# Issuing a layer's input-projection weight loads earlier in the program of a two-layer diffusion backbone

## Chip, cores, metric

One Trainium2 chip, eight cores, one program on all of them. Cores 0 to 3 compute one latent sequence each (2048 tokens), cores 4 to 7 eight context sequences of 256 tokens each; they share no data, only the memory. Time is the device time of the slowest core in microseconds; lower is better.

## What is computed

Each of two layers normalises its input with a modulated RMSNorm, feeds four token mixers from one combined input projection `w_in`, merges their outputs through sigmoid gates, and ends with a SwiGLU feed-forward part.

```python
def token_mixers(h, s0, rows, lb, p):
    z = h @ p["w_in"]
    a_val, a_gate, q, f_fw, f_bw, i_in, g_out, c_b, c_c, c_x, d_in, merge = jnp.split(z, offsets, axis=-1)
    u = a_val * jax.nn.sigmoid(a_gate)                                   # mixer A: conv, width 31
    u = along_grid(lambda t: depthwise_conv(t, p["conv_a_w"]), u, rows, vertical=False) + p["conv_a_b"]
    y_a = jax.nn.silu(layernorm(u, p["ln_a_g"], p["ln_a_b"])) @ p["w_out_a"]
    y_b, s_final = hgrn2_branch(q, f_fw, f_bw, i_in, g_out, s0, lb, ...) # mixer B: gated recurrence
    u = along_grid(lambda t: depthwise_conv(t, p["conv_c_w"]), c_c * c_x, rows, vertical=True)
    y_c = (c_b * u) @ p["w_out_c"]                                       # mixer C: conv, width 3
    u = along_grid(multiscale_pool, d_in, rows, vertical=True)           # mixer D: pooling
    ...
    return merged @ p["w_o"], s_final

def trunk_layer(x, mod, s0, rows, lb, p):
    h = rmsnorm(x, p["norm_mix_g"]) * (1 + sc_m) + sh_m
    mix, s_final = token_mixers(h, s0, rows, lb, p)
    x = x + g_m * mix
    h = rmsnorm(x, p["norm_ffn_g"]) * (1 + sc_f) + sh_f
    return x + g_f * swiglu(h, p["ffn_w13"], p["ffn_w2"]), s_final
```

D_MODEL is 1024; a column block of `w_in` that a mixer reads is 128, 256 or 512 columns wide.

## The kernel before

A core keeps its 2048 tokens in SBUF for the whole run, channels on partitions: `x` (fp32) and the normalised `h` (bf16), as 8 chunks of 128 channels by 4 groups of 512 tokens. A layer runs as a row of stages: norm (`rms_to_h`), B, A, C, D, merge, a second norm, and the FFN in two halves. The program begins with a prologue that loads `x` and computes four blocks of the modulation vector from `ada_w` (`mod_block`, matmuls at L505).

**Order and waits.** A small scheduler class (`Sched`) emits every instruction and tracks, per key, who last wrote and who reads; it puts semaphore waits ahead of an instruction for the ones it depends on. Each engine runs its own list in order. `op` (L107) emits a compute instruction, `dma` (L128) a DMA, whose issue stands at L142. `fence()` (L150) is called at the head of each stage, where SBUF tiles are reused:

```python
    def fence(self):
        toks = [(k, self.cnt[k], self.sem[k]) for k in ("pe", "dve", "act", "pool") if self.cnt[k] > 0]
        toks += [(("d", i), self.dcnt[i], self.dsems[i]) for i in range(len(self.dsems)) if self.dcnt[i] > 0]
        for e in ("pe", "dve", "act"):
            for t in toks:
                self._wait(e, t)
        self.fence_toks = toks
```

The operations of POOL and the DMAs on SP wait for the same list (`fence_toks`); a weight DMA on POOL does not, unless it is `scoped`.

**Weights.** All weights pass through three buffers of SBUF, `wp[0..2]`, each holding 4096 bf16 columns. `wload` (L416) takes the next one in rotation (skipping a pinned one) and issues one DMA on POOL's queue for each piece of its list; a DMA on POOL converts fp32 to bf16 on the way. A piece of `w_in` with 128 columns is 256 KB in SBUF. The only wait ahead of such an issue is for the matmuls that read the buffer's last contents, so POOL's list runs ahead of the other engines until it meets a buffer still in use, or one of POOL's own operations (in the norms).

**The layer's head.** At L612 a fence opens the layer, at L615 a second one precedes the norm (L616), at L622 a third precedes B. The norm squares `x` on ACT, POOL and DVE (L559, L562), sums over channels on PE (L564) and writes `h` on ACT and POOL (L592, L596).

**Mixer B** (L620 on) runs for two pairs of heads, p = 0 and 1. It first loads the start states, `s0t`, with eight small DMAs on SP, and copies them to bf16 on ACT (`s0b`, L649). For each p it loads two lists (L656, L657): wA with q, f_fw and f_bw, and wBb with i and g, that is five pieces, of which v_tm needs wBb. v_tm (L667) is computed in four groups of 32 matmuls, in two rotating PSUM banks, each group evacuated by ACT (L672). Then a pipeline of eight jobs follows (`prep`, `kv`, `sc`), whose projections are the matmuls at L685 (`zmm_g`); at the end wBb's second half is read once more for the output gate (L846 to L856).

**Mixers A, C, D** load their columns right behind their fences (L878, L942, L943, L995) and use `zmm` (L468). In A the conv runs as 31 taps on DVE for each half of the channels (L897, L903); in layer 0, 20 deferred blocks of the modulation vector are computed between the taps (`mod_step`, L902), each with a load of `ada_w`. A's buffer is pinned until L906.

**Merge and FFN** use `Stream`, which keeps up to three loads of the rotation ahead.

Of the kernel before, what the change touches and what calls it, by code (L numbers as in the profile page):

```python
# [336 lines left out]
def build_program(n_layers=L, taps=(), stop_after=None):  # L337
# [36 lines left out]
    def U(prefix):  # L374
        uid[0] += 1
        return f"{prefix}{uid[0]}"

    with ExitStack() as es0:
# [34 lines left out]

        wstate = {"i": 0, "pinned": set()}

        def wload(src_ap, nparts, shape_free, pin=False):  # L416
            i = wstate["i"]
            while i in wstate["pinned"]:
                i = (i + 1) % NWB
            wstate["i"] = (i + 1) % NWB  # L420
            if pin:
                wstate["pinned"].add(i)
            pieces = src_ap if isinstance(src_ap, list) else [src_ap]
            n = int(np.prod(shape_free))
            assert n * len(pieces) <= WB and len(pieces) <= 4
            keys = [("wp", i, k) for k in range(4)]
            for k, pc in enumerate(pieces):
                dst = wp[i][0:nparts, k * n:(k + 1) * n]
                if len(shape_free) == 2:
                    dst = dst.rearrange("p (a b) -> p a b", b=shape_free[1])  # L430
                wk_ = [keys[k]] + (keys[len(pieces):] if k == 0 else [])
                S.dma("pool", dst, pc, writes=wk_, dma_us=2.0 + nparts * n * 4 / 150e3)
            return wp[i], keys

        def wunpin():
            wstate["pinned"].clear()
# [172 lines left out]
        for l in range(n_layers if stop_after != "prep" else 0):  # L609
          try:  # L610
            with ExitStack() as esl:
                S.fence()  # L612
                ob_out = T(esl, U("ob_out"), [128, 2, NT], BF16)
                with ExitStack() as es:
                    S.fence()  # L615
                    rms_to_h(l, am[:, l, :], 0, es)  # L616
# [4 lines left out]
                with ExitStack() as es:  # L621
# [31 lines left out]
                    for p in range(2):  # L653
                        cols1 = [OFF["q"] + p * 128, OFF["f_fw"] + p * 128, OFF["f_bw"] + p * 128]
                        cols2 = [OFF["i"] + p * 128, OFF["g"] + p * 128]
                        wA, kA = wload([w_kc(w_in[l], c_, 128) for c_ in cols1], 128, (8, 128))  # L656
                        wBb, kB = wload([w_kc(w_in[l], c_, 128) for c_ in cols2], 128, (8, 128))  # L657
                        wq = lambda kc: (0 * 8 + kc) * 128
                        wf = [lambda kc: (1 * 8 + kc) * 128, lambda kc: (2 * 8 + kc) * 128]
                        wi = lambda kc: (0 * 8 + kc) * 128  # L660
                        wg = lambda kc: (1 * 8 + kc) * 128
                        for tq in range(4):
                            bank = zbank()
                            for ti in range(4):
# [173 lines left out]
                        for step in range(NJ + 1):  # L838
                            run_sched(S, prep(step + 1) if step + 1 < NJ else None,
                                      kv(step) if step < NJ else None,  # L840
                                      sc(step - 1) if step >= 1 else None)
                        for g in range(NG):
                            gs = slice(g * GT, (g + 1) * GT)
                            op("act", lambda e: e.activation(out=sqb[:], in_=o_acc[:, gs], func=AF.Square),
                               reads=[("o_acc", g, 0), ("o_acc", g, 1)], writes=["sqb"])
                            op("pe", lambda e: e.matmul(ps[5][:], lhsT=blk_bf, rhs=sqb[:], start=True, stop=True),  # L846
                               reads=["sqb", "cbf"], writes=[("ps", 5)])
                            op("act", lambda e: e.activation(out=f_t[:], in_=ps[5][:], func=AF.Sqrt, bias=epsD, scale=1.0 / 64),
                               reads=[("ps", 5), "mpk"], writes=["f_t"])
                            op("dve", lambda e: e.reciprocal(out=f_t[:], in_=f_t[:]), reads=["f_t"], writes=["f_t"])  # L850
                            bank = zbank()
                            zmm(bank, wBb, kB, wg, 128, g)
                            op("act", lambda e: e.activation(out=k_t[:], in_=ps[bank][:], func=AF.Silu), reads=[("ps", bank)], writes=["k_t"])
                            op("dve", lambda e: e.tensor_tensor(out=f_t[:], in0=f_t[:], in1=o_acc[:, gs], op=ALU.mult),
                               reads=["f_t", ("o_acc", g, 0), ("o_acc", g, 1)], writes=["f_t"])
                            op("dve", lambda e: e.scalar_tensor_tensor(out=ob_out[:, p, gs], in0=f_t[:], scalar=cp(f"hng{l}", p, 1), in1=k_t[:],  # L856
                                                                       op0=ALU.mult, op1=ALU.mult),
                               reads=["f_t", "k_t", "cpk"], writes=[("ob_out", p, g)])
# [8 lines left out]
                with ExitStack() as es:  # L867
# [7 lines left out]
                    var = T(es, U("var"), [128, GT])  # L875
                    tn = T(es, U("tn"), [128, GT])
                    op("dve", lambda e: e.memset(upad[:].rearrange("p a b -> p (a b)"), 0.0), writes=["upad"])
                    wt, wkey = wload(w_kc(w_in[l], 0, 512), 128, (8, 512), pin=True)  # L878
                    for ch in range(2):
                        for g in range(NG):  # L880
                            bank = zbank()
# [18 lines left out]
                        for k in range(1, 31):  # L900
                            if k % 3 == 0:
# [2 lines left out]
                                                                       in1=accv, op0=ALU.mult, op1=ALU.add),  # L904
                               reads=["upad", "cpk", ("acc", ch)], writes=[("acc", ch)])
                    wunpin()  # L906
                    for g in range(NG):
                        gs = slice(g * GT, (g + 1) * GT)
                        for ch in range(2):
                            op("act", lambda e: e.activation(out=accb[:], in_=acc[:, ch, gs], func=AF.Copy), reads=[("acc", ch)], writes=["accb"])  # L910
                            op("pe", lambda e: e.matmul(ps[4][:], lhsT=ones_bf, rhs=accb[:], start=(ch == 0), stop=(ch == 1)),  # L911
                               reads=["accb", "cbf"], writes=[("ps", 4)])
                            op("act", lambda e: e.activation(out=sq2[:], in_=acc[:, ch, gs], func=AF.Square), reads=[("acc", ch)], writes=["sq2"])
                            op("pe", lambda e: e.matmul(ps[5][:], lhsT=ones_bf, rhs=sq2[:], start=(ch == 0), stop=(ch == 1)),
                               reads=["sq2", "cbf"], writes=[("ps", 5)])
                        op("dve", lambda e: e.tensor_scalar(out=mean[:], in0=ps[4][:], scalar1=1.0 / 256, scalar2=0.0, op0=ALU.mult, op1=ALU.add),
                           reads=[("ps", 4)], writes=["mean"])
                        op("dve", lambda e: e.tensor_tensor(out=var[:], in0=mean[:], in1=mean[:], op=ALU.mult), reads=["mean"], writes=["var"])
                        op("dve", lambda e: e.scalar_tensor_tensor(out=var[:], in0=ps[5][:], scalar=1.0 / 256, in1=var[:],
                                                                   op0=ALU.mult, op1=ALU.subtract),  # L920
                           reads=[("ps", 5), "var"], writes=["var"])
                        op("act", lambda e: e.activation(out=var[:], in_=var[:], func=AF.Sqrt, bias=epsD, scale=1.0), reads=["var", "mpk"], writes=["var"])
                        op("dve", lambda e: e.reciprocal(out=var[:], in_=var[:]), reads=["var"], writes=["var"])
                        for ch in range(2):
                            op("dve", lambda e: e.tensor_tensor(out=tn[:], in0=acc[:, ch, gs], in1=mean[:], op=ALU.subtract),
                               reads=[("acc", ch), "mean"], writes=["tn"])
                            op("dve", lambda e: e.tensor_tensor(out=tn[:], in0=tn[:], in1=var[:], op=ALU.mult), reads=["tn", "var"], writes=["tn"])
                            op("act", lambda e: e.activation(out=ua_out[:, ch, gs], in_=tn[:], func=AF.Silu,
                                                             bias=cp(f"lab{l}", ch, 1), scale=cp(f"lag{l}", ch, 1)),
                               reads=["tn", "cpk"], writes=[("ua_out", ch, g)])  # L930
# [4 lines left out]
                with ExitStack() as es:  # L935
# [3 lines left out]
                    accc = T(es, U("accc"), [128, NT])  # L939
                    tmpc = T(es, U("tmpc"), [128, GT])  # L940
                    op("dve", lambda e: e.memset(ucp[:], 0.0), writes=["ucp"])
                    wt1, wk1 = wload(w_kc(w_in[l], OFF["c_b"], 512), 128, (8, 512))  # L942
                    wt2, wk2 = wload(w_kc(w_in[l], OFF["c_x"], 256), 128, (8, 256))  # L943
                    for ch in range(2):
                        for g in range(NG):
                            bank = zbank()
# [39 lines left out]
                with ExitStack() as es:  # L986
# [5 lines left out]
                    rr = T(es, U("rr"), [128, NT])  # L992
                    op("dve", lambda e: e.memset(ud[:], 0.0), writes=["ud"])
                    op("dve", lambda e: e.memset(wk[:], 0.0), writes=["wk"])
                    wt, wkey = wload(w_kc(w_in[l], OFF["d"], 256), 128, (8, 256))  # L995
                    for ch in range(2):
                        for g in range(NG):
                            bank = zbank()
# [230 lines left out]
```

How the kernel before makes its waits and increments, by code:

```python
    def _wait(self, e, tok):  # L46
        key, val, sem = tok
        if key == e and e == "pe":
            return
        if self.seen[e].get(key, 0) >= val:
            return
        self.engs[e].wait_ge(sem, val)
        self.nwaits += 1
        self.seen[e][key] = val
# [52 lines left out]
    def op(self, e, fn, reads=(), writes=(), expect=(), dur=None, aset=None):  # L107
        reads, writes = self._flat(reads), self._flat(writes)
        for (k_, t_) in expect:
            assert self.lastw.get(k_) == t_, f"emission-order violation on {k_}"
        t0 = self.est_start(e, reads, writes, aset)
        if e == "act" and aset is not None:
            self.actset = aset
        if e == "pool":
            for t in getattr(self, "fence_toks", []):
                self._wait(e, t)
        self._deps(e, reads, writes)
        inst = fn(self.engs[e])
        self.cnt[e] += 1
        self.ninst += 1
        inst.then_inc(self.sem[e], 1)
        tok = (e, self.cnt[e], self.sem[e])
        self.efree[e] = t0 + (dur if dur is not None else {"pe": 0.25, "act": 0.6, "dve": 0.65, "pool": 1.2}.get(e, 0.5))
        self.tfin[(e, self.cnt[e])] = self.efree[e]
        self._commit(tok, reads, writes)
        return tok
# [1 line left out]
    def dma(self, e, out, in_, reads=(), writes=(), scoped=False, dma_us=None):  # L128
# [11 lines left out]
        for tk in self._dep_toks(reads, writes):  # L140
            t0 = max(t0, self.tfin.get((tk[0], tk[1]), 0.0))
        self.engs[e].dma_start(out=out, in_=in_).then_inc(self.dsems[i], 16)
        self.ninst += 1
```

## Time and profile before

| | us |
|---|---|
| median of 2 runs (3728.53 to 3729.48) | 3729.0 |
| the profiled execution, device time | 3719.02 |
| its span, slowest core (core 3) | 3717.9 |
| spans of the eight cores | 3701.1 to 3717.9 |
| PE busy (share of the span) | 2409.2 (65%) |
| DVE busy | 1897.7 (51%) |
| ACT busy | 937.7 (25%) |
| POOL busy | 428.2 (12%) |

Times in all rows are microseconds from the start of the span of core 3. Engines: PE is TensorE's matmuls, PEld its weight loads, DVE VectorE, ACT ScalarE, POOL GpSimd, SPq the queue of SyncE. A DMA issue appears as an instruction of the engine that issues it, and its data lands later. "L468" is a line of the kernel. The first norm of layer 0 runs from 71 to 122, B from there to 573, A to 825; layer 1 begins at 1873.

### The profile page before, as it was taken

To read this page: it belongs to the slowest core of one execution; us is meant where nothing else is said; L and a number is where in the kernel's file an instruction comes from. 1 tells how busy PE (TensorE), PEld (TensorE's weight loads), DVE (VectorE), ACT (ScalarE), POOL (GpSimd) and SP (SyncE) were. 2 spreads that over 40 slices of the span, in tenths; PEclk is the share of its full clock that TensorE was granted. 3 is DMA by queue.
4 is the path that set the end of the run, shared out by engine and by line. 5 is a ranking of instruction groups with operands and counts; after the bars stand their busy time and mean duration, and the time that the engine had idled before them with its cause. 6 is when DMAs were issued, how large, how long until landed. Compare 5 with 4: busy or idle time off the path is not lost.

```text
span 3717.9 us, 39875 instructions; the slowest of 8 cores (3701.1 to 3717.9 us)
## 1 busy us (share of the span) xinstructions
PE 2409.2 (65%) x12304; PEld 1097.9 (30%) x12304; DVE 1897.7 (51%) x2625; ACT 937.7 (25%) x1689; POOL 428.2 (12%) x433
## 2 busy tenths in 40 slices
PE   1365653325199977999946565510427999699996
PEld 0233321102044423444423333200102444244442
DVE  1376667856555542222236667687583554322224
ACT  1454541030022221101035455201101221310112
POOL 2300000100111032001040000000002110410103
PEclk9966665557599978999966666655768999799997
DMA  6201007810244104424220000000005420242432
GB/s 149 25 4 19 4 15 102 118 19 0 23 44 41 27 1 40 47 31 40 32 25 4 9 14 15 7 6 0 0 0 53 42 36 4 29 43 35 40 43 91
DMA packets 274815, 118.65 MB, mean 32 GB/s; under 512 B 206640, under 2 KB 266288, under 8 KB 274608
## 3 DMA queue, kind: packets, MB, share of 16 engines
q0 software_dynamic: 253584, 95.80, 23.0%
q1 hardware_dynamic: 21024, 20.30, 2.0%
q8 instruction: 105, 1.72, 0.2%
q14 instruction: 102, 0.84, 0.1%
HBM read 201.36 MB, written 10.49 MB: 57 GB/s over the span
## 4 chain that ended last, share of the span: by engine, by line
PE 58%; DVE 23%; issue 7%; ACT 5%; DMA 4%; POOL 3%; DVEq 0%; ACTq 0%; POOLq 0%; SPq 0%
PE ps L468 33%; PE ps L1167 8%; DVE acc L903 6%; PE ps L685 4%; PE ps L1120 3%; PE ps L1083 2%; DVE khT L751 2%; DVE Sbuf L782 2%; DMA wp<-ada_w 2%; PE ps L756 1%; DMA wp<-w_in 1%; PE ps L824 1%; DVE f_t L850 1%; POOL h L596 1%; PE ps L818 1%
## 5 line engine op out<-in xcount | busy, mean ns | idle before, releaser
L468 PE MATMUL ps<-h,wp 128*128 128x512 bf16 x5760 | 1350.8, 391 | 302.8 <-DVE upad L886 73.7
L468 PEld LDWEIGHTS ps<-h,wp 128*128 128x128 bf16 x5760 | 569.2, 100 | 1029.0 <-issue 406.7
L1152 DVE TENSOR_TENSOR act<-ps,sil 128x512 bf16<-128x512 f32 x176 | 121.7, 692 | 516.6 <-PE ps L468 511.1
L1167 PE MATMUL ps<-act,wp 128*128 128x512 bf16 x1408 | 304.5, 379 | 0.0
L903 DVE SCALAR_TENSOR_TENSOR acc<-upad,cpk_sb,acc 128x2048 f32<-128x2048 f32 x120 | 282.1, 2351 | 11.3 <-DVE acc L903 0.5
L1149 ACT ACTIVATE sil<-ps 128x512 f32<-128x512 f32 x176 | 105.1, 597 | 646.9 <-PE ps L468 646.9
L1095 ACT ACTIVATE sg<-ps 128x512 f32<-128x512 f32 x256 | 152.8, 597 | 397.1 <-PE ps L468 373.1
L786 ACT ACTIVATE Sbf<-Sbuf 128x128 bf16<-128x128 f32 x512 | 155.9, 308 | 200.3 <-DVE Sbuf L782 170.6
L1170 DVE SCALAR_TENSOR_TENSOR x<-ps,mod,x 128x512 f32<-128x512 f32 x128 | 96.1, 751 | 207.7 <-PE ps L1167 207.7
L756 PE MATMUL ps<-v_tm,khT 128*128 128x128 bf16 x512 | 65.9, 271 | 202.0 <-DVE khT L751 202.0
L685 PE MATMUL ps<-h,wp 128*128 128x512 bf16 x512 | 177.7, 509 | 28.1 <-DVE qp L723 16.6
L782 DVE SCALAR_TENSOR_TENSOR Sbuf<-Sbuf,e_t,ps 128x128 f32<-128x128 f32 x448 | 153.8, 343 | 74.5 <-PE ps L756 36.8
L142 POOL DMA_DIRECT2D wp<-w_in x92 | 81.2, 908 | 948.4 <-PE ps L824 305.8
L1167 PEld LDWEIGHTS ps<-act,wp 128*128 128x128 bf16 x1408 | 137.7, 98 | 166.2
L142 POOL DMA_DIRECT2D wp<-ffn_w x104 | 94.2, 912 | 727.6 <-PE ps L468 534.8
L577 DVE TENSOR_TENSOR ntmp<-x,rstd 128x512 f32<-128x512 f32 x160 | 129.5, 872 | 73.8 <-ACT rstd L569 73.2
L564 PE MATMUL ps<-sq,cbf_sb 128*128 128x512 bf16 x160 | 79.7, 588 | 121.8 <-POOL sq L562 59.2
L1098 DVE TENSOR_TENSOR pr<-ps,sg 128x512 f32<-128x512 f32 x128 | 88.5, 692 | 136.5 <-PE ps L468 131.2
L562 POOL TENSOR_TENSOR sq<-x 128x512 bf16<-128x512 f32 x80 | 95.0, 1202 | 360.0 <-DVE x L1123 179.6
L505 PE MATMUL ps<-cs_bf,wp 128*128 128x1 bf16 x768 | 23.6, 165 | 171.1 <-DMA wp<-ada_w 147.7
L911 PE MATMUL ps<-accb,cbf_sb 128*128 128x512 bf16 x16 | 9.1, 571 | 180.1 <-ACT accb L910 180.1
L559 ACT ACTIVATE sq<-x 128x512 bf16<-128x512 f32 x60 | 35.5, 615 | 341.1 <-issue 334.3
(149 smaller groups left out, 2714.0 us busy)
## 6 DMA issues: line engine op xcount, KB each, us to landing
wp<-ada_w POOLq DMA_DIRECT2D x24, 1024.0 KB, 11.8
wp<-ffn_w POOLq DMA_DIRECT2D x88, 256.0 KB, 5.2
wp<-w_in POOLq DMA_DIRECT2D x84, 256.0 KB, 7.5
wp<-ffn_w POOLq DMA_DIRECT2D x16, 704.0 KB, 7.2
x<-xT SPq DMA_DIRECT2D x32, 256.0 KB, 21.5
yT<-ntmp SPq DMA_DIRECT2D x32, 256.0 KB, 2.7
wp<-w_in POOLq DMA_DIRECT2D x4, 1024.0 KB, 9.6
wp<-w_o POOLq DMA_DIRECT2D x4, 1024.0 KB, 8.5
```

The costliest lines, as they stand in the source:

```text
L142: self.engs[e].dma_start(out=out, in_=in_).then_inc(self.dsems[i], 16)
L468: op("pe", lambda e: e.matmul(ps[bank][0:M, :], lhsT=lhsT, rhs=h[:, kc, g * GT:(g + 1) * GT], start=(kc == 0), stop=(kc == KC - 1)), reads ...
L577: yield OP("dve", lambda e: e.tensor_tensor(out=tt[:], in0=x[:, kc, gs], in1=rt[:], op=ALU.mult), reads=[("x", kc, g), rt.name], writes=[t ...
L685: yield OP("pe", lambda e: e.matmul(ps[bank][:], lhsT=lhsT, rhs=h[:, kc, g * GT:(g + 1) * GT], start=(kc == 0), stop=(kc == KC - 1)), read ...
L782: yield OP("dve", lambda e: e.scalar_tensor_tensor(out=Sbuf[:, slot, :], in0=sp_ap, scalar=e1_t[:, dcol:dcol + 1], in1=ps[kvb][:, j * 128: ...
L786: tok_ = yield OP("act", lambda e: e.activation(out=Sbf[:, slot, :], in_=Sbuf[:, slot, :], func=AF.Copy), reads=[("Sbuf", slot)], writes=[ ...
L903: op("dve", lambda e: e.scalar_tensor_tensor(out=accv, in0=upad[:, :, k:k + 64], scalar=cp(f"caw{l}", ch * 31 + k, 1), in1=accv, op0=ALU.m ...
L1095: op("act", lambda e: e.activation(out=sgt_[:], in_=ps[gb][:], func=AF.Sigmoid), reads=[("ps", gb)], writes=[sgt_.name])
L1120: op("pe", lambda e: e.matmul(ps[bank][:], lhsT=wt[:, m * 512 + nn * 128:m * 512 + nn * 128 + 128], rhs=merged[:, m, gs], start=(m == 0), ...
L1149: op("act", lambda e: e.activation(out=st_[:], in_=ps[b1][:], func=AF.Silu), reads=[("ps", b1)], writes=[st_.name])
L1152: op("dve", lambda e: e.tensor_tensor(out=act[:, jj, gs], in0=ps[b2][:], in1=st_[:], op=ALU.mult), reads=[("ps", b2), st_.name], writes=[( ...
L1167: op("pe", lambda e: e.matmul(ps[bank][:], lhsT=wt[:, jj * 256 + nn * 128:jj * 256 + nn * 128 + 128], rhs=act[:, jj, gs], start=(jj == 0), ...
```

## The change

`wload` takes an optional buffer number. The loads for B of both pairs are issued between the layer's first and second fence, into buffers 0, 1 and 2: BA0 (wA of p=0, three pieces), BI (i and g of both p, four pieces) and BA1 (wA of p=1, three pieces). The loads of A, C and D are each moved up by a stage or part of one. What is computed stays the same.

```diff
-        def wload(src_ap, nparts, shape_free, pin=False):
-            i = wstate["i"]
+        def wload(src_ap, nparts, shape_free, pin=False, buf=None):
+            i = wstate["i"] if buf is None else buf
             while i in wstate["pinned"]:
+                assert buf is None
                 i = (i + 1) % NWB
             wstate["i"] = (i + 1) % NWB
@@ head of the layer
                 S.fence()
                 ob_out = T(esl, U("ob_out"), [128, 2, NT], BF16)
+                pre = {}
+                wcol = lambda nm, p_: w_kc(w_in[l], OFF[nm] + p_ * 128, 128)
+                pre["BA0"] = wload([wcol("q", 0), wcol("f_fw", 0), wcol("f_bw", 0)], 128, (8, 128), buf=0)
+                pre["BI"] = wload([wcol("i", 0), wcol("g", 0), wcol("i", 1), wcol("g", 1)], 128, (8, 128), buf=1)
+                pre["BA1"] = wload([wcol("q", 1), wcol("f_fw", 1), wcol("f_bw", 1)], 128, (8, 128), buf=2)
                 with ExitStack() as es:
                     S.fence()
                     rms_to_h(l, am[:, l, :], 0, es)
@@ mixer B, in the loop over p
-                        wA, kA = wload([w_kc(w_in[l], c_, 128) for c_ in cols1], 128, (8, 128))
-                        wBb, kB = wload([w_kc(w_in[l], c_, 128) for c_ in cols2], 128, (8, 128))
+                        wA, kA = pre["BA0"] if p == 0 else pre["BA1"]
+                        wBb, kB = pre["BI"]
...
-                        wi = lambda kc: (0 * 8 + kc) * 128
-                        wg = lambda kc: (1 * 8 + kc) * 128
+                        wi = lambda kc, p=p: ((2 * p) * 8 + kc) * 128
+                        wg = lambda kc, p=p: ((2 * p + 1) * 8 + kc) * 128
@@ mixer B, behind the eight jobs
+                        if p == 0:
+                            pre["A"] = wload(w_kc(w_in[l], 0, 512), 128, (8, 512), pin=True, buf=0)
@@ mixer A
-                    wt, wkey = wload(w_kc(w_in[l], 0, 512), 128, (8, 512), pin=True)
+                    wt, wkey = pre["A"]
...
                     wunpin()
+                    pre["C1"] = wload(w_kc(w_in[l], OFF["c_b"], 512), 128, (8, 512))
+                    pre["C2"] = wload(w_kc(w_in[l], OFF["c_x"], 256), 128, (8, 256))
@@ mixer C
-                    wt1, wk1 = wload(w_kc(w_in[l], OFF["c_b"], 512), 128, (8, 512))
-                    wt2, wk2 = wload(w_kc(w_in[l], OFF["c_x"], 256), 128, (8, 256))
+                    wt1, wk1 = pre["C1"]
+                    wt2, wk2 = pre["C2"]
+                    pre["D"] = wload(w_kc(w_in[l], OFF["d"], 256), 128, (8, 256))
@@ mixer D
-                    wt, wkey = wload(w_kc(w_in[l], OFF["d"], 256), 128, (8, 256))
+                    wt, wkey = pre["D"]
```

## Rows read from the trace of the kernel before

**Rows 1.** Chain of waits, layer 0's head: start us, us, what.
```profile
67.92 1.24 PE ps L505 x32
...
71.12 0.55 POOL sq L562
...
125.37 16.99 DMA wp<-w_in
```

**Rows 2.** Chain of waits, end of layer 0 and head of layer 1.
```profile
1795.74 75.99 PE ps L1167 x352
...
1873.39 0.96 POOL sq L562
...
1927.39 10.91 DMA wp<-w_in
```

**Rows 3.** Timeline of POOL, then DVE: start, us, engine, line, operation [idle before <-releaser].
```profile
289.99 1.76 POOL L142 DMA_DIRECT2D wp<-w_in  x2 [161.09 <-PE ps L818]
355.76 0.88 POOL L142 DMA_DIRECT2D wp<-w_in  x1 [64.02 <-PE ps L667]
...
567.55 0.87 POOL L142 DMA_DIRECT2D wp<-ada_w  x1 [65.14 <-PE ps L468]
...
599.68 0.15 DVE L509 TENSOR_TENSOR mod<-ps,cpk_sb 128x4 f32<-128x4 f32 x1
```

**Rows 4.** Timeline, head of mixer B in layer 0.
```profile
121.83 7.07 POOL L142 DMA_DIRECT2D wp<-w_in  x8
123.52 6.65 SPq L142 DMA_DIRECT2D s0t<-s  x8
141.88 0.63 ACT L649 ACTIVATE s0b<-s0t 128x512 bf16<-128x512 f32 x1 [20.93 <-DMA s0t<-s]
...
142.49 9.91 PE L667 MATMUL ps<-wp,h 128*128 128x128 bf16 x128 [32.14 <-DMA wp<-w_in]
...
148.92 0.60 ACT L672 ACTIVATE v_tm<-ps 128x512 bf16<-128x512 f32 x1 [2.17 <-PE ps L667]
150.71 0.60 ACT L672 ACTIVATE v_tm<-ps 128x512 bf16<-128x512 f32 x1 [1.19 <-PE ps L667]
...
152.23 1.89 PE L685 MATMUL ps<-h,wp 128*128 128x512 bf16 x8
```

**Rows 5.** Timeline of POOL, heads of the two merge stages.
```profile
1002.91 10.54 POOL L142 DMA_DIRECT2D wp<-w_in  x12
...
1035.48 0.71 POOL L142 DMA_DIRECT2D wsm<-w_out_b  x1 [21.34 <-DMA wsm<-w_out_a]
...
2805.54 10.54 POOL L142 DMA_DIRECT2D wp<-w_in  x12
...
2828.23 0.71 POOL L142 DMA_DIRECT2D wsm<-w_out_b  x1 [11.45 <-DMA wsm<-w_out_a]
```

**Rows 6.** Instructions on tile s0t: duration in ns min/median/max, first and last start.
```profile
L142 SPq DMA_DIRECT2D s0t<-s x16: 496/640/1377, 123.5 to 1931.5; - x16
```

**Rows 7.** DMA issues: tile, queue, count, KB each, median us to landing.
```profile
st<-Sbuf SPq DMA_DIRECT2D x128, 16.0 KB, 1.8
```

**Rows 8.** Timeline, head of mixer B in layer 1.
```profile
1925.62 6.57 SPq L142 DMA_DIRECT2D s0t<-s  x8
1938.18 0.63 ACT L649 ACTIVATE s0b<-s0t 128x512 bf16<-128x512 f32 x1 [15.21 <-DMA s0t<-s]
...
1947.92 1.89 PE L685 MATMUL ps<-h,wp 128*128 128x512 bf16 x8
```

**Rows 9.** Instructions on tile wp: ns min/median/max; landing of its DMAs.
```profile
L685 PE MATMUL ps<-h,wp x512: 376/590/634, 152.2 to 2302.3; 128*128 128x512 bf16 x171
...
DMA to landing us min/median/max: 4.3/6.8/52.8
```

**Rows 10.** The page, granted clock in 40 slices of 93 us, in tenths.
```profile
PEclk9966665557599978999966666655768999799997
```

**Rows 11.** The page, costliest groups: busy, mean ns | idle before.
```profile
L685 PE MATMUL ps<-h,wp 128*128 128x512 bf16 x512 | 177.7, 509 | 28.1 <-DVE qp L723 16.6
```

## The prediction

> **What bounds the kernel now.** I read the chain of waits first, because the change is about when loads are issued, and a load is worth something only where it stands on the chain. Look for stretches that the chain calls "DMA wp<-w_in". Ahead of mixer B there is one in each layer, 16.99 us in layer 0 [rows 1] and 10.91 us in layer 1 [rows 2]. Ahead of mixers A, C and D there is none. So of the prefetches in the diff only the first can find a gain, and the next views say why.
>
> The timeline of POOL shows how early the other loads go out already. POOL carries nothing in the mixers but these issues, so it runs ahead and waits only for a buffer. A's weights in layer 0 go out at 355.76, more than 200 us before DVE is among A's taps at 599.68, and p=1's second list (i, g) at 289.99 [rows 3]. Moving these calls up in the program moves nothing that anybody waits for.
>
> The timeline of B's head shows the 20 us that the change aims at: POOL issues eight pieces from 121.83 on (7.07 us), PE begins v_tm at 142.49, and the first forget-gate matmul (L685) follows at 152.23 [rows 4]. One more thing is to be seen there: ACT's s0b (L649) starts only at 141.88, when the eight small s0t loads have landed, and the four evacuations of v_tm (L672) stand behind it on ACT's queue.
>
> **The change part by part.** What decides is where the three calls stand: after the layer's first `S.fence()` and before the second, which comes just ahead of `rms_to_h`. `fence()` collects the count of every DMA semaphore issued so far, and PE, DVE and ACT wait for all of them; POOL's operations wait for the same list. So the norm, under which the loads were to hide, cannot begin until all ten pieces have landed. The load is not overlapped, it is moved in front of the norm, and ten pieces are waited for now where v_tm waited for five.
>
> When can these pieces go out? BA0 goes to buffer 0. In layer 0 the four ada_w blocks used buffers 0, 1, 2, 0, so BA0 waits for the last block, whose matmuls end at 67.92 + 1.24 = 69.16 [rows 1]; with half a microsecond for POOL's wait (an estimate, between nothing and the 1.96 us from there to the norm's first square) it goes out at 69.7. BI and BA1 stand behind it on POOL. For layer 1 I count the rotation through the changed layer 0: A pinned to 0, twenty ada_w loads alternating 1 and 2, then C1, C2, D to 0, 1, 2, ten loads of the merge stage, eleven and four of the FFN, twice. Both w2 streams then fill 0, 1, 2, 0, so buffer 0 is read by the last quarter of the FFN, which ends at 1795.74 + 75.99 = 1871.7 [rows 2]. Nothing is early here either: issue begins at 1872.2.
>
> How long do ten pieces take? The nearest rows are the bursts at the head of the merge stage, twelve pieces of the same form and one of 64 KB behind them, for which the next issue waits: 1002.91 to 1035.48 is 32.6 us in layer 0, and 2805.54 to 2828.23 is 22.7 us in layer 1 [rows 5]. Over 12.25 pieces that is 2.66 and 1.85 us each, so ten take 26.6 or 18.5. Layer 0 is also the slower one at the head of B (17.0 against 10.9 us on the chain), so I take 26.6 for layer 0, and the middle, 22.5, for layer 1.
>
> Cost, layer 0: 69.7 + 26.6 + 0.2 for the last waits is 96.5, where the norm's first square on POOL started at 71.12 [rows 1]: +25.4. Cost, layer 1: 1872.2 + 22.5 + 0.2 is 1894.9 against 1873.39 [rows 2]: +21.5. Together +46.9.
>
> The bursts of [rows 5] stretch by 1.85 to 2.66 us with each piece, though all are in flight at once. The Trainium skill, page "DMA: Bandwidth & Descriptors", section "Anatomy of one DMA", fits a POOL-issued DMA as about 2.0 us plus its bytes over 436 GB/s, an estimate of 2.6 us for a piece of 256 KB. By that the issuing alone would set the burst, the two costs would be about 10 us each, and the sum about -5 us; the bursts do not agree.
>
> Gain, layer 0: with the weights there, PE can begin v_tm at some 122.1. Its first two groups took 6.43 us (142.49 to 148.92) and need no evacuation, since two banks rotate; the third needs ACT, and ACT is held by s0b. So s0t is what is late next. SP issues it from 123.52 on [rows 4]. The eight issues took 6.65 us beside POOL's burst; at the shortest one, 496 ns [rows 6], they take 4.0; I take 5.3. Landing is 1.8 us by SP's other transfers of 16 KB [rows 7], since no w_in burst is in flight any more. That gives 130.6; with s0b's 0.63 and an evacuation's 0.60 it is 131.9; two groups at 1.79 (148.92 to 150.71) end at 135.5, and the first L685 starts at 135.6 in place of 152.23: -16.6.
>
> Gain, layer 1: SP starts at 1925.62 [rows 8], so s0t has landed at 1932.7 and the first evacuation is done at 1934.0. Two groups take 3.6 at the fast rate and 6.4 at that of the first two; with the middle, L685 starts at 1939.1 in place of 1947.92: -8.8. Together -25.4.
>
> The other edits at nothing: A's load goes out when p=0's first list has been read (289.99) instead of at 355.76; without the 200 us of cover it would cost a burst of some 10 us. The first ada_w load inside A now waits until p=1 has read BI out, so that it goes out at 567.55 together with the second [rows 3]; DVE takes up its result only at 599.68, 32 us later, where two loads of a megabyte are eight pieces by size, 21 us at most by the rate above. Without that cover the rest would stand between two taps. C1, C2 and D find the same free buffers as before.
>
> Sum: +46.9 - 25.4 = +21.5 us on the profiled span of 3717.9. That execution took 3719.0, ten less than the median of 3729.0; I carry the difference over to the median: 3729.0 + 21.5 = 3751 (rounded up).
>
> **The rivals.**
> (1) The loads hide after all: the fence does not hold the norm. The row for it is that POOL's issues take only 7.07 us for eight and the norm gives 50 us of cover; against it is the code of `fence()`. Only the gain would be left: 3729 - 25 = 3704.
> (2) The burst lands nearly as fast as it is issued. Ten issues at 0.884 (7.07 / 8) are 8.8, and the fastest landing of any weight DMA is 4.3 us [rows 9]: 13.1 per burst. The norms start 11.9 and 12.1 late, 24.0 - 25.4 = -1: 3728. The longer bursts of this trace speak against it. The page cited above speaks for it.
> (3) s0t takes the place of the weights entirely: it lands as late as before even without the burst beside it. Then s0b starts at 141.88 and 1938.18 [rows 4, 8], and L685 follows 4.9 to 6.4 us later, at 146.8 and 1944.4: gains of 5.4 and 3.5, sum +38: 3767. SP's issues end by 130.2, which speaks against it.
> (4) Slower by far: the later start leaves TensorE at its 1.2 GHz level through all of mixer B. L685 runs at 509 ns in the mean [rows 11] and at 634 in its slowest form [rows 9]: 512 times 125 ns is 64 us, of which the chain holds nine tenths (4.4% of the span of 177.7 us busy), 59. With +21.5 that is +80: 3809. It passes two per cent from some 53 us on, a mean over 620 ns. Against it: the granted clock is about 0.6 in nearly all slices of B in both layers [rows 10], though 0.9 stands at its head in layer 0 and 0.6 in layer 1.
>
> **How the numbers follow.** Forecast 0.78, rival 1 0.06, rival 2 0.08, rival 3 0.06, rival 4 0.02. The forecast's own range comes from the unknown prices. Low: 18.5 us for both bursts (costs 17.3 and 17.5) and s0t issued in 4.0 with fast groups (gains 17.9 and 11.6): +5, 3734. High: 26.6 in both (costs 25.4 and 25.6) with slow s0t issue and slow groups (gains 12.6 and 6.2): +32, 3761. Reaching to rival 3 above and a little below for the spread of runs gives 3732 to 3768, which leaves out rivals 1, 2 and 4, 0.16. Two per cent, 75 us, is about what a measurement of this kernel can tell from no change. Only rival 4 passes it, and I keep as little again for what I have not seen: slower 0.03, within 0.96, faster 0.01.
>
> **What would show it.** In the profile after: no squares (L562, L559) before about 96 in layer 0, with PE, DVE and ACT idle from 70 on while ten pieces land; the same for some 21 us after the FFN of layer 0. Then v_tm begins within 0.5 us of the norm's end, stops after two groups, and ACT's s0b ends that wait, not a w_in DMA. The heads of A, C and D keep their lengths. The prediction is wrong if the squares start at 71 (rival 1), if the idle stretch is some 13 us (rival 2), if s0b starts 20 us after the norm's end (rival 3), or if a head of A, C or D changes.

## The result: the load was moved in front of the norm, and 26 us were lost

The changed kernel takes 3753 us (median) where the kernel before takes 3728: a ratio of 1.007 (95% interval 1.0054 to 1.0085), or +26 us (+20 to +32). These and all ratios below leave out executions in which the cores of one die ran at a lower clock. The profiled execution took 3753.4 us with a span of 3752.2 on its slowest core, core 2.

The chain of waits of the changed kernel (start us, us, what) answers to [rows 1, 2]. Lines are those of the changed kernel: a square of the norm on POOL, L562 before, is L563; v_tm, L667 before, is L673; L685 is now L691.

```profile
70.03 1.24 PE ps L506 x32
71.80 0.86 POOL wp L142
79.59 17.63 DMA wp<-w_in
97.36 0.62 POOL sq L563
...
154.71 2.05 DMA s0t<-s
...
158.10 5.40 PE ps L673 x64
...
1904.06 13.02 DMA wp<-w_in
1917.40 0.60 POOL sq L563
```

The weight DMA is still on the chain in both layers, and it has changed places: before, it stood behind the norm and ahead of v_tm (125.37 and 1927.39); now it stands behind the prologue or the FFN and ahead of the norm. The norm's first square on POOL starts at 97.36 where it started at 71.12.

The timeline of layer 0's head (start us, busy us, engine, line, what; in brackets the idle time ahead of it on that engine and what ended it) answers to [rows 4].

```profile
71.80 8.74 POOL L142 DMA_DIRECT2D wp<-w_in  x10 [42.86 <-PE ps L506]
97.30 1.15 ACT L560 ACTIVATE sq<-x 128x512 bf16<-128x512 f32 x2 [90.76 <-DMA wp<-w_in]
97.36 4.48 POOL L563 TENSOR_TENSOR sq<-x 128x512 bf16<-128x512 f32 x4 [16.82 <-DMA wp<-w_in]
148.27 5.39 PE L673 MATMUL ps<-wp,h 128*128 128x128 bf16 x64 [11.68 <-POOL h L597]
150.25 5.06 SPq L142 DMA_DIRECT2D s0t<-s  x8
156.84 0.63 ACT L655 ACTIVATE s0b<-s0t 128x512 bf16<-128x512 f32 x1 [9.65 <-DMA s0t<-s]
157.37 1.06 ACT L678 ACTIVATE v_tm<-ps 128x512 bf16<-128x512 f32 x2
158.10 5.40 PE L673 MATMUL ps<-wp,h 128*128 128x128 bf16 x64 [4.43 <-ACT v_tm L678]
163.59 2.01 PE L691 MATMUL ps<-h,wp 128*128 128x512 bf16 x7
```

Ten issues take 8.74 us. The squares read `x`, not weights, and yet POOL waits 16.8 us more behind its issues for "DMA wp<-w_in", and ACT starts together with it. Behind the norm the change does what it is for: v_tm follows `h` without a weight to wait for. Then it stops after 64 matmuls, because ACT is held by s0b, and s0b by the small start-state loads. Layer 1 shows the same:

```profile
1896.26 8.75 POOL L142 DMA_DIRECT2D wp<-w_in  x10 [55.92 <-PE ps L1178]
1917.40 3.48 POOL L563 TENSOR_TENSOR sq<-x 128x512 bf16<-128x512 f32 x3 [12.39 <-DMA wp<-w_in]
1976.25 0.63 ACT L655 ACTIVATE s0b<-s0t 128x512 bf16<-128x512 f32 x1 [9.23 <-DMA s0t<-s]
1977.51 5.36 PE L673 MATMUL ps<-wp,h 128*128 128x128 bf16 x64 [4.26 <-ACT v_tm L678]
```

The stages, worked out from the traces as means over the eight cores (us). "Norm 0" is the time at which the first norm's first square starts on POOL; "head" runs from the norm's last `h` to the first L685 (L691); B goes from there to A, which is counted from its first memset on DVE, and A to C; "FFN 0" runs from the first SiLU on ACT (L1160) to layer 1's first square, so that layer 1's wait lies in it.

| kernel | norm 0 | head 0 | B 0 | A 0 | FFN 0 | head 1 | B 1 | A 1 | mean span |
|---|---|---|---|---|---|---|---|---|---|
| before | 71.7 | 28.7 | 423.3 | 252.2 | 454.7 | 22.1 | 424.8 | 250.7 | 3709.5 |
| after | 95.9 | 15.4 | 425.1 | 253.1 | 475.7 | 14.6 | 422.8 | 251.5 | 3738.3 |
| difference | +24.2 | -13.3 | +1.8 | +0.9 | +21.0 | -7.4 | -2.0 | +0.7 | +28.8 |

The stages left out moved by at most 1.1 us each, +2.9 in sum. Costs of 45.2 us stand against gains of 20.7, which leaves 24.5; all stages together give 28.8.

### The profile page after: what moved, and what is told of

The parts are those of the page before. It is cut to its first block, busy times and chain, and to the rows that moved or that the text cites. A ratio compares the mean times of both kernels' runs of the same rounds, so it can differ in the third digit from the quotient of the medians.

```text
span 3752.2 us, 39681 instructions; the slowest of 8 cores (3721.9 to 3752.2 us)
## 1 busy us (share of the span) xinstructions
PE 2403.6 (64%) x12106; PEld 1102.6 (29%) x12304; DVE 1897.1 (51%) x2625; ACT 936.9 (25%) x1689; POOL 428.2 (11%) x433
## 4 chain that ended last, share of the span: by engine, by line
PE 57%; DVE 23%; issue 8%; ACT 5%; DMA 4%; POOL 3%; DVEq 0%; SPq 0%; ACTq 0%; POOLq 0%; another core or an unknown queue 0%
PE ps L469 32%; PE ps L1178 8%; DVE acc L911 6%; PE ps L691 4%; PE ps L1131 3%; PE ps L1094 2%; DVE Sbuf L788 2%; DMA wp<-ada_w 2%; DVE khT L757 2%; DMA wp<-w_in 1%; PE ps L762 1%; PE ps L830 1%; PE ps L824 1%; ACT h L593 1%; POOL h L597 1%
## 5 line engine op out<-in xcount | busy, mean ns | idle before, releaser
L1178 PE MATMUL ps<-act,wp 128*128 128x512 bf16 x1380 | 303.1, 379 | 1.5
L1160 ACT ACTIVATE sil<-ps 128x512 f32<-128x512 f32 x176 | 105.1, 597 | 647.7 <-PE ps L469 647.7
L691 PE MATMUL ps<-h,wp 128*128 128x512 bf16 x484 | 176.9, 530 | 30.8 <-DVE qp L729 14.1
L1178 PEld LDWEIGHTS ps<-act,wp 128*128 128x128 bf16 x1408 | 137.8, 98 | 166.1
L563 POOL TENSOR_TENSOR sq<-x 128x512 bf16<-128x512 f32 x80 | 94.6, 1197 | 289.5 <-DVE x L1134 179.8
```

The lines of the kernel that those rows point to most:

```text
L691: yield OP("pe", lambda e: e.matmul(ps[bank][:], lhsT=lhsT, rhs=h[:, kc, g * GT:(g + 1) * GT], start=(kc == 0), stop=(kc == KC - 1)), read ...
L1160: op("act", lambda e: e.activation(out=st_[:], in_=ps[b1][:], func=AF.Silu), reads=[("ps", b1)], writes=[st_.name])
L1178: op("pe", lambda e: e.matmul(ps[bank][:], lhsT=wt[:, jj * 256 + nn * 128:jj * 256 + nn * 128 + 128], rhs=act[:, jj, gs], start=(jj == 0), ...
```

## The experiments

The theory is that the second fence counts the prefetches' semaphores and holds the norm until the last piece has landed, and that s0t is what is late next. Rivals are that the norm is held by POOL's issue list or by a late buffer rather than by the fence, and that the moved loads of A, C and D have a part in it. Each kernel is compared with the kernel before on the same chip; the table has the columns of the one above without A.

| kernel | ratio (95%) | norm 0 | head 0 | B 0 | FFN 0 | head 1 | B 1 | mean span |
|---|---|---|---|---|---|---|---|---|
| before | | 71.7 | 28.7 | 423.3 | 454.7 | 22.1 | 424.8 | 3709.5 |
| e1 | 1.0004 (0.9965 to 1.0043) | 78.9 | 16.1 | 421.6 | 462.6 | 14.1 | 426.4 | 3707.1 |
| e2 | 1.0066 (1.0040 to 1.0093) | 72.5 | 28.4 | 438.8 | 455.0 | 22.9 | 438.0 | 3741.6 |
| e3 | 1.0067 (1.0044 to 1.0090) | 97.0 | 16.1 | 421.4 | 476.2 | 14.7 | 424.1 | 3737.3 |
| e5 | 1.0012 (0.9992 to 1.0031) | 85.5 | 17.1 | 428.4 | 460.1 | 15.6 | 426.6 | 3717.5 |
| e6 | 1.0012 (1.0000 to 1.0024) | 91.6 | 15.7 | 422.2 | 461.8 | 14.9 | 424.5 | 3716.3 |
| e7 | 0.9965 (0.9949 to 0.9981) | 78.5 | 15.7 | 422.0 | 456.3 | 15.0 | 425.0 | 3700.9 |
| e8 | 0.9949 (0.9930 to 0.9969) | 78.1 | 11.2 | 422.7 | 456.4 | 11.6 | 423.5 | 3690.5 |
| e9 | 1.0052 (1.0004 to 1.0100) | 96.6 | 10.0 | 424.7 | 474.1 | 10.6 | 420.1 | 3720.5 |
| e10 | 1.0005 (0.9995 to 1.0016) | 72.4 | 28.5 | 424.0 | 455.0 | 21.7 | 430.4 | 3715.6 |

**e1: the same three loads, one line later.** Against the changed kernel:

```diff
-                pre["BA0"] = wload(...); pre["BI"] = wload(...); pre["BA1"] = wload(...)
                 with ExitStack() as es:
                     S.fence()
+                    pre["BA0"] = wload(...); pre["BI"] = wload(...); pre["BA1"] = wload(...)
                     rms_to_h(l, am[:, l, :], 0, es)
```

> The same ten pieces go to the same buffers, but are issued behind the second fence, so that the fence does not count them. Theory (the fence holds the norm until all ten have landed): the norm's first square on POOL waits only for the ten issues on POOL's own queue, 8.8 us, so it starts near 79 in layer 0 where the changed kernel has 97, and some 8 us late in layer 1 instead of 21. With the gain at B's head kept (13.3 and 7.4 us in the mean of the cores), the sum is 16 - 20.7 = -5 us against the kernel before. Rival (the burst of ten pieces itself slows the cores, by contention, wherever it is issued): the norm starts late or runs longer by about the same 45 us in all and the kernel stays near +25.

Timeline of e1, both layers:

```profile
71.47 8.74 POOL L142 DMA_DIRECT2D wp<-w_in  x10 [41.56 <-PE ps L506]
72.78 1.15 ACT L560 ACTIVATE sq<-x 128x512 bf16<-128x512 f32 x2 [66.23 <-issue]
80.14 4.58 POOL L563 TENSOR_TENSOR sq<-x 128x512 bf16<-128x512 f32 x4
...
1869.04 8.76 POOL L142 DMA_DIRECT2D wp<-w_in  x10 [55.92 <-PE ps L1178]
1877.72 4.58 POOL L563 TENSOR_TENSOR sq<-x 128x512 bf16<-128x512 f32 x4
```

The pieces go out at the same time, in the same order, and ACT starts its squares at 72.78 while they are in flight. The norm is late by 7.2 and 7.9 us, no longer by 24.2 and 21.0, and the gains at the heads stay (28.7 to 16.1, 22.1 to 14.1). So the fence was the wait. What is left is not a wait for data: POOL's first square has no idle time ahead of it, it stands behind 8.74 us of issues in POOL's list. The rival falls: the norm itself takes 50.8 us in e1 as in the kernel before, beside the same burst. By the time, 1.0004 (-13 to +16 us), the expected -5 can't be told from 0.

**e3: only B's loads moved, between the fences; A, C and D as in the kernel before.** Its edit is the first three parts of the diff ahead of the prediction, up to mixer B's loop.

> Only B's ten pieces are issued ahead of the norm, between the two fences; the loads of A, C and D stay where they were. Theory: the whole loss is here, +25 us against the kernel before (stalls of 24 and 21 us, gains of 13.3 and 7.4). Rival: part of the loss comes from the other moves, so that this kernel is 5 us or more below the changed one.

POOL's timeline of e3:

```profile
70.08 8.74 POOL L142 DMA_DIRECT2D wp<-w_in  x10 [41.06 <-PE ps L506]
98.14 4.48 POOL L563 TENSOR_TENSOR sq<-x 128x512 bf16<-128x512 f32 x4 [19.32 <-DMA wp<-w_in]
```

1.0067 against 1.007 for the whole change: within the two intervals, all of the loss comes with B's loads.

**e2: only A, C and D moved.** In this kernel A's load takes the next buffer in rotation.

```diff
@@ mixer B, at the end of p's part
+                        if p == 0:
+                            pre["A"] = wload(w_kc(w_in[l], 0, 512), 128, (8, 512), pin=True)
@@ mixer A, C, D: as in the change
```

> Only the loads of A, C and D are moved up, B's loads stay where they were before. (A's load stands behind the end of p=0, since the buffers of the kernel before are in use until then.) Theory: POOL had issued these loads early anyway, so nothing changes: 0 us, within 3. Rival: these moves are worth something, or cost something (A was 0.7 to 0.9 us longer on all cores of the changed kernel): a few us either way.

A miss: +25 us, nearly all in B (+15.5 and +13.2). The rotation explains it. A's load took the buffer behind p=0's two (buffer 0 in layer 0, since p=0 has 1 and 2 there), into which p=1's first list goes in the kernel before, and p=1's two lists went to the buffers that p=0 was still reading. POOL's and PE's timelines in e2, and behind them PE's at the same place in the kernel before:

```profile
297.67 2.63 POOL L142 DMA_DIRECT2D wp<-w_in  x3 [168.97 <-PE ps L825]
359.89 3.62 PE L468 MATMUL ps<-h,wp 128*128 128x512 bf16 x8
364.06 1.76 POOL L142 DMA_DIRECT2D wp<-w_in  x2 [63.76 <-PE ps L468]
370.14 9.28 PE L668 MATMUL ps<-wp,h 128*128 128x128 bf16 x128 [6.63 <-DMA wp<-w_in]
```

```profile
354.95 2.55 PE L667 MATMUL ps<-wp,h 128*128 128x128 bf16 x32
```

p=1's i and g go out at 364.06, when p=0's output gate (L468) has been read, and v_tm begins at 370.14 instead of 354.95: 15.2 us, about the length that B grew by. A load that nobody waits for became harmful by the buffer it took.

**e10: the moves of A, C and D with POOL's order left as it was.** A's load stands behind p=1's two lists.

```diff
                         wBb, kB = wload([w_kc(w_in[l], c_, 128) for c_ in cols2], 128, (8, 128))
+                        if p == 1:
+                            pre["A"] = wload(w_kc(w_in[l], 0, 512), 128, (8, 512), pin=True)
@@ mixer A, C, D: as in the change
```

> The loads of A, C and D are moved up as far as the buffers of the kernel before allow without changing the order of POOL's list: A's load stands behind p=1's two lists instead of behind A's fence, C's and D's stand where the change puts them. Theory (e2_acd_only lost its 25 us because A's load took the buffer that held p=1's early list, so that both lists of p=1 went out late; the moves by themselves change nothing): 0 us against the kernel before, and B back at 422 to 425 us in both layers, where e2_acd_only had 438. Rival (moving A's load into B costs by itself, by the pinned buffer or by traffic inside B): B stays near 438 and the kernel near +25.

1.0005 (0.9995 to 1.0016), and a B of 424.0 in layer 0: e2's loss is gone with the order restored, and the early loads of A, C and D by themselves bring nothing that this comparison shows (-2 to +6 us). B in layer 1 was 5.6 us longer in this one profile; the comparison of times doesn't show it.

**e5: half the pieces in front of the fence.** Only what p=0 needs; p=1's lists, A, C and D as before.

```diff
                 pre["BA0"] = wload([...q, f_fw, f_bw of p=0...], 128, (8, 128), buf=0)
-                pre["BI"] = wload([...four pieces...], 128, (8, 128), buf=1)
-                pre["BA1"] = wload([...three pieces...], 128, (8, 128), buf=2)
+                pre["BI"] = wload([wcol("i", 0), wcol("g", 0)], 128, (8, 128), buf=1)
```

> As the kernel with B's loads alone, but only the five pieces of p=0 are issued between the fences; p=1 loads where it did before. Theory (the stall is the landing of the burst, about 2.4 us for each piece behind 1 to 2 us of start): stalls of some 13 and 12 us in place of 24 and 21, so +25 - 21 = +4 us against the kernel before, the same as moving the wait from behind the norm to ahead of it. Rival (a fixed cost of a load beside the fence, whatever its size): stalls stay above 18 us and the kernel near +20.

POOL's timeline of e5:

```profile
72.78 4.37 POOL L142 DMA_DIRECT2D wp<-w_in  x5 [43.45 <-PE ps L506]
86.90 4.48 POOL L563 TENSOR_TENSOR sq<-x 128x512 bf16<-128x512 f32 x4 [9.75 <-DMA wp<-w_in]
...
1861.15 2.62 POOL L142 DMA_DIRECT2D wp<-w_in  x3 [36.93 <-PE ps L1176]
1880.14 1.76 POOL L142 DMA_DIRECT2D wp<-w_in  x2 [16.37 <-PE ps L1176]
1886.44 4.48 POOL L563 TENSOR_TENSOR sq<-x 128x512 bf16<-128x512 f32 x4 [4.54 <-DMA wp<-w_in]
```

In layer 0 half the pieces cost 13.8 us where ten cost 24.2, so the stall goes by the number of pieces. Layer 1 missed: +5.4 and not some 12. Fewer loads had shifted the rotation, buffer 0 came free 19 us earlier (1861.15 against 1880.14 for the next buffer), and three pieces were issued under the last quarter of the FFN's closing matmuls, 76 us in all [rows 2]. Only the two of BI were still in flight. That the time, +4 us (1.0012, -3 to +12), came out as expected is in part luck: layer 1's stall was some 7 us less than expected, and B in layer 0 is 5.1 us longer (427 to 430 us on every core), which no run explains.

**e6: the loads stay between the fences, in whichever buffers are oldest.** The `buf=` arguments of the changed kernel are dropped.

```diff
-                pre["BA0"] = wload([...], 128, (8, 128), buf=0)
-                pre["BI"] = wload([...], 128, (8, 128), buf=1)
-                pre["BA1"] = wload([...], 128, (8, 128), buf=2)
+                pre["BA0"] = wload([...], 128, (8, 128))
+                pre["BI"] = wload([...], 128, (8, 128))
+                pre["BA1"] = wload([...], 128, (8, 128))
@@ behind p=0's jobs
-                            pre["A"] = wload(w_kc(w_in[l], 0, 512), 128, (8, 512), pin=True, buf=0)
+                            pre["A"] = wload(w_kc(w_in[l], 0, 512), 128, (8, 512), pin=True)
```

> As the changed kernel, between the two fences, but the three lists take the buffers of the rotation, oldest first, in place of 0, 1, 2 by name. Then BA0 and BI go out while the last ada_w blocks (layer 0) or the last half of the FFN (layer 1) still run, and only BA1's three pieces wait for the last reader. Theory (the stall is the landing of what is issued behind the last reader): three pieces stall the norm by about 8 us in each layer in place of 24 and 21; with the gains kept, 16 - 21 + 2 (the longer A) = -3 us against the kernel before. Rival (the number of pieces ahead of the fence decides, not when they go out): +25. Second rival: the early pieces delay the x and ada_w loads in layer 0 by as much, so that layer 0 keeps its +10 and only layer 1 gains.

POOL and PE in e6's timeline:

```profile
44.95 2.63 POOL L142 DMA_DIRECT2D wp<-w_in  x3 [14.90 <-PE ps L506]
60.81 3.50 POOL L142 DMA_DIRECT2D wp<-w_in  x4 [13.24 <-PE ps L506]
74.33 0.99 PE L506 MATMUL ps<-cs_bf,wp 128*128 128x1 bf16 x32 [14.28 <-DMA wp<-ada_w]
76.09 2.63 POOL L142 DMA_DIRECT2D wp<-w_in  x3 [11.77 <-PE ps L506]
92.14 4.48 POOL L563 TENSOR_TENSOR sq<-x 128x512 bf16<-128x512 f32 x4 [13.42 <-DMA wp<-w_in]
...
1884.76 2.64 POOL L142 DMA_DIRECT2D wp<-w_in  x3 [15.49 <-PE ps L1178]
1893.50 4.48 POOL L563 TENSOR_TENSOR sq<-x 128x512 bf16<-128x512 f32 x4 [6.10 <-DMA wp<-w_in]
```

Layer 1 came out as expected: seven pieces land under the FFN, three are waited for, +7.1. Layer 0 did not: +19.9 (the second rival had +10 there). There the seven early pieces went out beside the prologue's own loads, the last ada_w block, which the prologue waits for, started at 74.33 instead of 67.92 [rows 1] (means of the cores, 74.2 and 68.5), and BA1 waits for that block's buffer. An early load held up the one that is waited for now. The time, 1.0012, is +4 us (0 to +9) in place of the expected -3.

**e7: e6's buffers and e1's place, behind the fence.**

> The lists take the oldest buffers and are issued behind the second fence, so nothing waits for their landing and only BA1's three issues (2.7 us) stand ahead of the norm on POOL. Theory: the norm starts 1 to 3 us late in each layer, gains of 13.3 and 8 are kept: -15 us against the kernel before, 3705 to 3712. Rival (early pieces delay the last ada_w block): layer 0's norm starts 5 us or more late and the sum is about -10.

POOL and PE in e7's timeline:

```profile
73.15 0.99 PE L506 MATMUL ps<-cs_bf,wp 128*128 128x1 bf16 x32 [15.48 <-DMA wp<-ada_w]
74.92 2.63 POOL L142 DMA_DIRECT2D wp<-w_in  x3 [12.97 <-PE ps L506]
77.54 3.06 POOL L563 TENSOR_TENSOR sq<-x 128x512 bf16<-128x512 f32 x3
...
1866.06 2.64 POOL L142 DMA_DIRECT2D wp<-w_in  x3 [15.49 <-PE ps L1178]
1868.69 4.51 POOL L563 TENSOR_TENSOR sq<-x 128x512 bf16<-128x512 f32 x4
```

Faster than the kernel before: 0.9965, that is -13 us (-19 to -7). In layer 1 three issues are left ahead of the square, and FFN 0 is only 1.6 us longer. In layer 0 the norm still starts 6.8 us late. Most of that is the last ada_w block, whose matmuls start 5.6 us later beside the early pieces than in the kernel before (means of the cores, 74.1 and 68.5); the three issues behind it make up the rest. This is the rival's sign; the time alone doesn't tell its -10 from the theory's -15.

**e8: e7 with s0t moved ahead of the norm as well,** its memset and its eight loads on SP behind the second fence:

```diff
                     pre["BA1"] = wload([...], 128, (8, 128))
+                    op("dve", lambda e: e.memset(s0t[:]..., 0.0), writes=["s0t"])
+                    (the eight S.dma("sp", s0t[...], s0_d[...]) of mixer B)
                     rms_to_h(l, am[:, l, :], 0, es)
@@ mixer B
-                    s0t = T(es, U("s0t"), [128, 4, 128])
-                    op("dve", lambda e: e.memset(s0t[:]..., 0.0), writes=["s0t"])
-                    (the eight S.dma)
```

> As e7_behind_fence_nat, and the eight s0t loads with their memset stand ahead of the norm as well. Theory (after the change s0t, not the weights, ends the wait at B's head): the four groups of v_tm run through in 9 to 10 us without the stop behind the second group, 5 to 6 us less in each layer than with s0t at its old place: -26 us against the kernel before. Rival (something else, such as the fence or the PSUM banks, stops the third group): the same time as e7_behind_fence_nat.

Timeline of e8, head of B in layer 0:

```profile
130.25 0.63 ACT L655 ACTIVATE s0b<-s0t 128x512 bf16<-128x512 f32 x1 [2.02 <-issue]
131.25 9.25 PE L673 MATMUL ps<-wp,h 128*128 128x128 bf16 x128 [13.62 <-ACT s0b L655]
```

v_tm runs its 128 matmuls in one piece. The heads are 4.4 and 3.4 us shorter than e7's, a little under what was expected; one reason is that v_tm starts 2.1 us behind the last `h` here, where e7 has 1.2 in layer 0 and 1.4 in layer 1. At 0.9949 (0.9930 to 0.9969), some 19 us under the kernel before where -26 was expected, it has the lowest ratio of all, though its interval overlaps e7's.

**e9: the changed kernel with s0t moved in the same way,** everything else as in the change.

> The changed kernel with one more edit: the s0t loads and their memset stand ahead of the norm, behind the second fence. Theory: B's heads lose the stop behind the second group, 5 to 6 us in each layer, so +25 - 12 = +13 us against the kernel before. Rival (s0t is hidden behind the slow first groups anyway): +25, unchanged.

ACT and PE in e9's timeline, layer 0:

```profile
149.43 0.63 ACT L655 ACTIVATE s0b<-s0t 128x512 bf16<-128x512 f32 x1 [1.48 <-POOL h L597]
149.92 9.33 PE L673 MATMUL ps<-wp,h 128*128 128x128 bf16 x128 [12.57 <-issue]
```

The heads shrink by 5.4 and 4.0 us (15.4 to 10.0, 14.6 to 10.6): that is the price of the second wait, measured by itself. The stall ahead of the norm stays (96.6). The time, 1.0052 (+1 to +37 us), fits the expected +13 but doesn't tell it from the rival's +25; the heads do.

## Why the prediction came out as it did

**The fence holds the norm: right.** It was read from `fence()`, and the releaser of the first squares is "DMA wp<-w_in" in both layers. e1 shows it, because only the order of the fence and the loads differs.

**When the pieces go out: right.** POOL's first issue was put at 0.5 us behind the last ada_w block; it came 0.5 us behind (70.03 + 1.24 = 71.27, then 71.80). In layer 1 the count of the rotation gave the FFN's last quarter as the reader of buffer 0, and the issue is released by that stage's L1178. (It is the last quarter of the closing matmuls, 19 of their 76 us [rows 2], not of the whole FFN.) e5 and e6 show how much hangs on this count: another buffer moves the issue by 19 us.

**How long ten pieces take: right within 1.4 us.** 71.80 to 97.30 is 25.5 us (26.6 in the prediction), 1896.26 to 1917.40 is 21.1 (22.5). The costs came to +24.2 and +21.0 (means of the cores) against +25.4 and +21.5. For layer 1 that is partly luck: the middle of two rows, 18.5 and 26.6, was taken without a reason for the middle. The fit that the Trainium skill gives for one DMA (page "DMA: Bandwidth & Descriptors", section "Anatomy of one DMA"), which the prediction cites beside its sum, makes an estimate of 8.74 + 2.6 = 11.3 us for such a burst. These traces do not agree, and the measurement decides.

**s0t is late next: right.** s0b starts 8.6 us after v_tm in layer 0 (148.27 to 156.84), where the prediction had 8.5 (122.1 to the 130.6 at which s0t has landed). e8 and e9 show that it is the wait.

**The step that failed: the gains at B's heads, 20.7 us for the 25.4 of the sum.** Its mechanism was right and its size was not, in two ways. First, the heads before were read on the slowest core, core 3, where they are 30.4 and 24.0 us; the mean of the cores is 28.7 and 22.1. That accounts for 1.7 and 1.9 us. Second, in layer 0 the last two groups of v_tm were priced at 1.79 us each, by the fast ones of [rows 4]; they took 5.40 together, 1.8 more. (In layer 1 they were priced at 5.0 and took 5.36, but s0t came 0.6 us sooner than priced, so there the whole miss is the slowest core's.)

The fast price held for groups that ran without a stop in front of them, which the traces show. Window from the start of the third group to the end of the fourth (length, then busy us of PE, PEld, DVE, ACT and POOL, then granted clock, DMA share and GB/s), core 3 of the kernel before, then core 2 of the changed one:

```profile
148.60:152.20 3.60, 3.60 (x68) 3.60 (x66) 0.00 (x0) 1.19 (x2) 0.00 (x0) 1.00 0.00 0
158.10:163.50 5.40, 5.40 (x64) 5.34 (x66) 0.00 (x0) 0.94 (x2) 0.00 (x0) 0.67 0.00 0
```

Before, the two groups take 3.7 us at a granted clock of 1.00 on all eight cores. In layer 0 of the changed kernel, behind the 4.4 us in which PE has nothing to do, they take 5.2 to 6.4 us at 0.56 to 0.70 on all eight. Where the clock stayed at 1.00 behind the stop (layer 1, cores 0 and 7) they take 3.7, and so they do on every core of e9, where the stop is gone. So the wait for s0t cost its own length and, on most cores, a slower stretch behind it. That the clock alone makes these groups slow is not shown: the first two groups of layer 0, which stand behind a wait too, take 5.0 to 6.4 us in both kernels, on most cores at a granted clock of 1.00.

The costs came out 1.7 us under the prediction, which hid part of the miss, and the stages that the sum put at nothing add 4.3. The time alone doesn't show any of this, since +21.5 lies inside the measured +20 to +32. One more step was wrong: the prediction took two per cent, 75 us, for what a measurement of this kernel can tell from no change, while the interval of the ratio, 1.0054 to 1.0085, is 12 us wide and stands clear of 1.

**A, C and D at nothing: right, for the buffers that the change gives them.** e3 equals the whole change, and e10 shows no difference. The heads of A, C and D, whose change would have been a sign against the prediction, moved by 0.1 us at most: from the last output of the stage before to the first matmul, A takes 2.1 to 2.2 us in both kernels, C 0.25 and 0.36, D 0.25 and 0.25. e2 shows how thin that cover is: the same early load in another buffer costs 25 us.

**Not foreseen.** A is 0.9 and 0.7 us longer in the changed kernel, and in e3, which leaves A's load where it was, 0.8 and 0.7. Some 0.6 of that is only where the count begins: A's memset on DVE comes 1.11 us behind B's last output in place of 1.73, while A's first matmul keeps its distance.

In the profiled execution the cores also lie further apart in B. The windows of 164 to 560 us (columns as above), core 2 first, core 4 second:

```profile
164.00:560.00 396.00, 234.55 (x1459) 122.72 (x1471) 255.16 (x610) 200.22 (x437) 0.95 (x1) 0.60 0.03 6
164.00:560.00 396.00, 222.39 (x1503) 121.06 (x1518) 263.06 (x620) 208.01 (x445) 0.95 (x1) 0.69 0.03 6
```

Cores 2 and 3 were granted 0.60 of full speed (core 4: 0.69) and took 434.2 and 435.1 us for B in layer 0, the other six 417.9 to 423.9. That is the place of the fourth rival, in small and on two cores. In e3, with the norm as late, no core takes over 423.5 there. In e10, where the norm is early and B's loads stand as in the kernel before, cores 4 and 6 take 437.5 and 437.6 us for B in layer 1 at a granted clock of 0.58, and core 5 takes 422.5 at 0.66. So a long B goes with a low clock, and it needs no late start; what lowers the clock on some cores of a run stays open.

**The other rivals** fell as their own signs said: the squares did not start at 71 (rival 1), the stall was not 13 us (rival 2), s0b did not come 20 us late (rival 3).

## What to carry to other kernels

Before moving a load up, look for a barrier between its new place and its use: one that counts the loads in flight turns the prefetch into a wait for all of it, and the cure can be one line (e1), a choice of buffers (e6), or both (e7). Then find what is late next before the gain is written down (e8), and count the buffer rotation and the loads that will be in flight beside it: both e2 and e6 lost time to a load that was merely early. A stage's price should be taken as the mean over the cores rather than from the slowest one, and a price read from an unbroken run of matmuls should not be used behind a stop.

## What the runs showed that was not expected

- Issues are work for the engine that makes them: ten weight DMAs take 8.74 us on POOL, and in e1 POOL's first square starts only when they are issued, though it needs none of their data.
- Early loads slowed a load that was waited for: with seven pieces out beside it (e6, e7) the last ada_w block's matmuls start at 74.33 and 73.15 instead of 67.92 in the kernel before and 70.03 in the changed one (means of the cores: 74.2 and 74.1, 68.5 and 68.7).
- The cores of one program differ by more than some of the effects looked for: the head of B in layer 0 takes 26.8 to 30.4 us over the eight cores of the kernel before, and B in layer 0 417.9 to 435.1 over those of the changed one.
